# RMS norms of a two-layer diffusion step with token sums on TensorE instead of VectorE

### Which function is being tuned?

```python
def rmsnorm(x, g):
    y = x * lax.rsqrt(jnp.mean(x * x, axis=-1, keepdims=True) + EPS)
    return y * g

# per layer, for 128 context tokens and 512 latent tokens of 1,024 channels
h = modulate(rmsnorm(x, norm1_g), shift1, scale1)
x = x + gate1 * token_mixers(h)          # attention, convolution, pooling, gated MLP
h2 = modulate(rmsnorm(x, norm2_g), shift2, scale2)
x = x + gate2 * expert_choice_ffn(h2)    # 16 experts
# after two layers
y = rmsnorm(x, final_g)
```

### What was edited?

The square of a chunk becomes the stationary operand of TensorE: for each of the five groups of 128 tokens (TT = 5) a product with one column of ones gives the sums with tokens on partitions, in one column per chunk. In the three norms at the start, after the experts and at the end, each chunk is summed this way; in the two mixer norms VectorE still adds seven chunks, and the eighth is summed beside them. VectorE reduces the columns; mean, root and reciprocal work on 128x5 elements; six products with the identity spread the result over all partitions in PSUM, from where VectorE multiplies.

```diff
+        inv = small[:, 66:66 + TT]
+        token_sums = PS[2][:, 0, HALF:HALF + TT * KC].rearrange("p (t k) -> p t k", t=TT)
+        inv_rows = PS[2][:, :, 0:HALF]
...
-            def norm_sum(key):
-                pe.wait_ge(S["square_used"], ADD_AT[key] + KC - 1)
-                over_partitions(PS[2], rstd, columns("half"), S["norm_sum"])
+            def sum_squares(src, at):
+                for t in range(TT):
+                    last = (pe.matmul if t == TT - 1 else mm)(
+                        token_sums[:, t, at:at + 1], src[:, t * P:(t + 1) * P], ones[:, 0:1], start=True, stop=True)
+                return last
+            def sum_chunk(l, k):
+                pe.wait_ge(S["squared"], SQ_AT["in", l] + k + 1)
+                last = sum_squares(sq2[:, k % 2, 0:TOK], k)
+                last.then_inc(S["norm_sum"] if k == KC - 1 else S["square_summed"], 1)
+            def norm_sum_mixed(l):
+                pe.wait_ge(S["square_used"], ADD_AT["mix", l] + KC - 2)
+                sum_squares(rstd, 0)
+                pe.wait_ge(S["squared"], SQ_AT["mix", l] + KC)
+                sum_squares(sq2[:, (KC - 1) % 2, 0:TOK], 1).then_inc(S["norm_sum"], 1)
+            def spread_inv(key):
+                pe.wait_ge(S["inv_ready"], NORM_AT[key] + 1)
+                for t in range(TT):
+                    for b in range(2):
+                        t0, t1 = max(t * P, b * HALF), min((t + 1) * P, (b + 1) * HALF)
+                        if t0 < t1:
+                            last = pe.matmul(inv_rows[:, b, t0 - b * HALF:t1 - b * HALF],
+                                             inv[:, t:t + 1].broadcast_to([P, P]), ident[:, t0 - t * P:t1 - t * P],
+                                             start=True, stop=True)
+                last.then_inc(S["inv_spread"], 1)
...
                     ada_rows(0, 0, PS[0])
                     pe.wait_ge(start_in, 16 * 2)
-                    norm_sum(("in", 0))
+                    for k in range(KC):
+                        sum_chunk(0, k)
                     ada_turn(0, 0, PS[0], ada_row)
+                    spread_inv(("in", 0))
                     ada_rows(0, 1, PS[1])
...
                 next_ada(("rows", 0))
-                norm_sum(("mix", l))
-                next_ada(("turn", 0), ("rows", 1), ("turn", 1), ("rows", 2))
+                norm_sum_mixed(l)
+                next_ada(("turn", 0))
+                spread_inv(("mix", l))
+                next_ada(("rows", 1), ("turn", 1), ("rows", 2))
...
                     last.then_inc(S["ffn_turned"], 1)
+                    if k:
+                        sum_chunk(l + 1, k - 1)
                 assert not pending
-                norm_sum(("in", l + 1))
+                sum_chunk(l + 1, KC - 1)
+                spread_inv(("in", l + 1))
...
             def square(key, k, src, n):
-                if k >= 3:
-                    sc.wait_ge(S["square_used"], ADD_AT[key] + k - 2)
-                dst = sq2[:, k % 2, 0:n] if k else rstd[:, 0:n]
+                if key[0] == "in":
+                    if k >= 2:
+                        sc.wait_ge(S["square_summed"], (KC - 1) * key[1] + k - 1)
+                    dst = sq2[:, k % 2, 0:n]
+                else:
+                    if k >= 3:
+                        sc.wait_ge(S["square_used"], ADD_AT[key] + k - 2)
+                    dst = sq2[:, k % 2, 0:n] if k else rstd[:, 0:n]
...
                 v.wait_ge(S["norm_sum"], NORM_AT[key] + 1)
-                inc(v.tensor_scalar(rstd[:, 0:TOK].rearrange("p (b t) -> p b t", b=2), PS[2][:, :, 0:HALF],
-                                    1.0 / D, EPS, ALU.mult, ALU.add), "var_ready")
+                columns = KC if key[0] == "in" else 2
+                link(v.tensor_reduce(inv, token_sums[:, :, 0:columns], AX, ALU.add))
+                inc(v.tensor_scalar(inv, inv, 1.0 / D, EPS, ALU.mult, ALU.add), "var_ready")
                 v.wait_ge(S["root_ready"], roots)
-                link(v.reciprocal(rstd[:, 0:TOK], rstd[:, 0:TOK]))
+                v.reciprocal(inv, inv).then_inc(S["inv_ready"], 1)
+                v.wait_ge(S["inv_spread"], NORM_AT[key] + 1)
...
-                    v.tensor_tensor(h[:, k, :], x[:, k, :], rstd[:, 0:TOK], ALU.mult).then_inc(S["xr_ready"], 1)
+                    v.tensor_tensor(by_half(h[:, k, :]), by_half(x[:, k, :]), inv_rows, ALU.mult).then_inc(S["xr_ready"], 1)
...
-                    for k in range(1, KC):
-                        add_square(("in", 0), k, TOK)
...
-                add_square(("mix", l), KC - 1, TOK)
...
-                    if k >= 2:
-                        add_square(("in", l + 1), k - 1, TOK)
...
-                add_square(("in", l + 1), KC - 1, TOK)
```

More of the change, by code:

```diff
@@ L117 @@
     _sq += BC if _key[0] == "conv" else KC
-    _add += (BC if _key[0] == "conv" else KC) - 1
+    _add += {"in": 0, "conv": BC - 1, "mix": KC - 2}[_key[0]]
     if _key[0] != "conv":
@@ L268, in step_kernel @@
         names = """x_stored x_back params_in cache_in ffn_zeroed dve_step pool_step
-            squared square_used norm_sum var_ready root_ready xr_ready h_ready ada_rows ada_row_in ada_turned ada_part_in ada_half mod_sum mod_ready
+            squared square_used square_summed norm_sum var_ready root_ready inv_ready inv_spread xr_ready h_ready ada_rows ada_row_in ada_turned ada_part_in ada_half mod_sum mod_ready
             tile_done conv_sig conv_in pool_in u_ready zv_ready q_in k_in v_in
@@ L871, in layer @@
                     ada_parts_in(0, 0, PS[0])
-                    root(1, rstd[:, 0:TOK])
+                    root(1, inv)
                     ada_rows_in(0, 1, PS[1], ada_row)
@@ L1009, in layer @@
                     ada_rows_in(l + 1, 0, PS[1], ada_row_next)
-                root(3 * l + 3, rstd[:, 0:TOK])
+                root(3 * l + 3, inv)
                 if l + 1 < LAYERS:
@@ L1076, in layer @@
                     square(("in", l + 1), k, x[:, k, :], TOK)
-                root(3 * l + 4, rstd[:, 0:TOK])
+                root(3 * l + 4, inv)
             for l in range(LAYERS):
@@ L1094, in inverse_root, with by_half @@
                 v.wait_ge(S["norm_sum"], NORM_AT[key] + 1)
-                inc(v.tensor_scalar(rstd[:, 0:TOK].rearrange("p (b t) -> p b t", b=2), PS[2][:, :, 0:HALF],
-                                    1.0 / D, EPS, ALU.mult, ALU.add), "var_ready")
+                columns = KC if key[0] == "in" else 2
+                link(v.tensor_reduce(inv, token_sums[:, :, 0:columns], AX, ALU.add))
+                inc(v.tensor_scalar(inv, inv, 1.0 / D, EPS, ALU.mult, ALU.add), "var_ready")
                 v.wait_ge(S["root_ready"], roots)
-                link(v.reciprocal(rstd[:, 0:TOK], rstd[:, 0:TOK]))
+                v.reciprocal(inv, inv).then_inc(S["inv_ready"], 1)
+                v.wait_ge(S["inv_spread"], NORM_AT[key] + 1)
+            def by_half(ap):
+                return ap.rearrange("p (b t) -> p b t", b=2)
             def normalise(key, roots):
@@ L1371, in _ @@
             for k in range(KC):
-                v.scalar_tensor_tensor(h[:, k, :], x[:, k, :], con("final_g", KC)[:, k:k + 1], rstd[:, 0:TOK],
+                v.scalar_tensor_tensor(by_half(h[:, k, :]), by_half(x[:, k, :]), con("final_g", KC)[:, k:k + 1], inv_rows,
                                        ALU.mult, ALU.mult).then_inc(out_ready, 1)
```

### What did one profiled run look like?

How to read it: one execution, slowest core, us unless ns; L and a number is a source line. 1 busy time by engine, 2 the same in 40 slices (tenths; PEclk the granted TensorE clock), 3 DMA queues, 4 the chain that set the end, 5 groups by cost and what they waited for, 6 DMA issues and landing times.

```text
span 3114.8 us, 70485 instructions
## 1 busy us (share of the span) xinstructions
PE 2841.2 (91%) x32596; PEld 2073.9 (67%) x32596; DVE 894.6 (29%) x1503; ACT 497.3 (16%) x862; POOL 316.6 (10%) x322
## 2 busy tenths in 40 slices
PE   6999999999997899999879999999999968999995
PEld 3555577666653788888745456666666548888884
DVE  3963222322115111111169432223321241111113
ACT  3012022332003000000020110233310120000001
POOL 0240000000000011111104110000000001111110
PEclk9999999999998999999989999999999979999997
DMA  7222301012126999999852221011120249999995
GB/s 320 108 115 108 123 30 60 30 57 77 66 81 247 330 403 405 405 405 406 323 202 108 90 92 57 30 60 59 55 88 27 98 160 363 406 404 404 403 405 214
DMA packets 59362, 609.03 MB, mean 196 GB/s; under 512 B 7344, under 2 KB 7344, under 8 KB 25072
## 3 DMA queue, kind: packets, MB, share of 16 engines
q1 hardware_dynamic: 38736, 550.52, 43.8%
q0 software_dynamic: 11520, 24.78, 3.3%
q10 hardware_dynamic: 8992, 32.11, 2.7%
HBM read 577.49 MB, written 29.88 MB: 195 GB/s over the span
## 4 chain that ended last, share of the span: by engine, by line
PE 67%; DMA 22%; DVE 8%; issue 2%; ACT 0%; SPq 0%; POOL 0%; DVEq 0%; ACTq 0%
PE ps L344 56%; DMA ring<-in_w_exp 19%; DVE region_b L1148 4%; PE ps L579 2%; PE ps L552 1%; PE ps L562 1%; DMA ring<-in_w_mix 1%; PE ps L633 1%; PE ps L616 1%; PE ps L723 1%; DVE rstd L1090 1%; DVE rstd L1098 1%; DMA region_b<-h_rows,rstd 0%; PE ps L494 0%; PE ps L554 0%
## 5 line engine op out<-in xcount | busy, mean ns | idle before, releaser
L344 PE MATMUL ps<-hT,ring 128*128 128x320 f32 (+2 forms) x3600 | 1022.8, 442 | 23.8 <-ACT hT L833 13.4
L344 PE MATMUL ps<-region_r,ring 128*64 128x80 f32 x24192 | 898.5, 235 | 101.3 <-DMA ring<-in_w_exp 77.1
L344 PEld LDWEIGHTS ps<-region_r,ring 128*64 128x64 f32 x24192 | 869.0, 138 | 135.6 <-issue 73.9
L344 PEld LDWEIGHTS ps<-hT,ring 128*128 128x128 f32 x3600 | 612.3, 192 | 386.1 <-issue 244.7
L344 PE MATMUL ps<-region_b,ring 128*128 128x320 f32 (+2 forms) x896 | 257.5, 439 | 3.4 <-DMA ring<-in_w_mix 3.4
L1148 DVE SCALAR_TENSOR_TENSOR region_b<-region_b,params 128x655 f32<-128x655 f32 x240 | 243.9, 1016 | 8.5
L344 PEld LDWEIGHTS ps<-region_b,ring 128*128 128x128 f32 x896 | 159.3, 191 | 75.5 <-issue 23.3
L1458 POOL DMA_INDIRECT region_b<-h_rows,rstd x68 | 62.6, 921 | 897.5 <-PE ps L732 564.0
L344 PE MATMUL ps<-region_x,ring 128*128 128x512 f32 (+1 forms) x480 | 139.4, 449 | 3.8 <-DVE region_x L1273 3.8
L1064 ACT ACTIVATE region_r<-ps 128x320 f32<-128x320 f32 x64 | 28.0, 437 | 646.0 <-PE ps L752 646.0
L1328 DVE COPY region_r<-ps 128x320 f32<-128x320 f32 x64 | 31.5, 491 | 341.1 <-PE ps L752 341.1
(11 more groups left out here) (196 smaller groups left out, 2135.0 us busy)
## 6 DMA issues: line engine op xcount, KB each, us to landing
ring<-in_w_exp SPq DMA_DIRECT2D x180, 2048.0 KB, 11.2
ring<-in_w_mix SPq DMA_DIRECT2D x62, 2048.0 KB, 8.9
ring<-in_w_first SPq DMA_DIRECT2D x8, 2048.0 KB, 9.5
ring<-in_w_ada SPq DMA_DIRECT2D x6, 2048.0 KB, 10.0
ring<-in_w_last SPq DMA_DIRECT2D x4, 2048.0 KB, 10.5
x_store<-region_m ACTq DMA_DIRECT2D x2, 2560.0 KB, 9.6
ffn_rows<-region_r ACTq DMA_DIRECT2D x4, 1280.0 KB, 15.5
region_m<-x_store ACTq DMA_DIRECT2D x2, 2560.0 KB, 10.5
```

Of the source, the lines that this page charges most:

```text
L344: ins = pe.matmul(*args, **kw)
```

### How fast was the old version?

| What | Before |
|---|---|
| Time, median of three runs | 3121.44 us (3117.95 to 3121.9) |
| Profiled execution: time, span | 3116.62 us, 3114.8 us |
| TensorE (PE) busy | 2841.2 us, 91% |
| VectorE (DVE) busy | 894.6 us, 29% |
| ScalarE (ACT) busy | 497.3 us, 16% |
| Mean granted TensorE clock | 0.97 of full speed |
| Chain that ended last | PE 67%, DMA 22%, DVE 8% |

### Faster or slower?

Run time stayed within half a per cent, up by 0.45%.

The kernel became slower: the ratio to the kernel before is 1.0045, with a 95% interval of 1.0031 to 1.0059; the median of seven runs is 3134.08 us (3124.47 to 3138.01), that of the kernel before, beside it, 3117.95 us. The profiled executions span 3135.5 us after and 3114.8 us before.

A forecast was written before the change was run, and what follows sets the result against it. Five short stretches, about 100 of 3,114.8 us, have a norm on the path that sets the end. High clock throughout gave 3108 us, low 3150 us; a clock rising midway gains about 3 us, 3118 us, range 3104 to 3140 us.

The forecast's parts named there:

- The step that failed: the clock: In the changed stretches: denser TensorE work makes the clock rise midway, about 3 us gained, 3118 us.
- The rival that came true: Both loops: one-column products keep the clock low and TensorE paces them, about 3140 us; chance of slower 0.33.
- the prediction's own sum for the lower clock: Low clock throughout: loops and start cost about 40 us against 9 us gained, 3150 us.
- A round of a loop at the lower clock: Loop after the experts: TensorE needs 1.33 + 2.5 = 3.8 us a round against 2.03 us, 14 us lost per loop.
- At the start the sums were to end 2 to 12 us later: At the start: TensorE's chunk sums end some 2 to 12 us later than VectorE's additions.
- A tail at the lower clock: Norm tails: 6.7 us with the last chunk in place of 8.44 us, 1.7 us gained per norm.
- as forecast in kind: First mixer norm: part of the gain ends in waits for conditioning and its weights.
- The reciprocal of 4.15 us: Norm tails: root and reciprocal of 4.15 us go; four small operations take about 1.2 us, by a 0.19 us reciprocal.
- the spreading: Norm tails: six products in two passes each, 3.0 us at the lower clock, about half at the higher.
- priced 1.9 us: Loop round at the higher clock: TensorE needs 0.66 + 1.25 = 1.9 us against 2.03 us, nothing lost.

### Why was the prediction wrong?

**The main cause.** The kernel became 0.45% slower because the sums of squares that moved to TensorE need ten weight loads of 128 columns per chunk, and TensorE ran them at 1.2 GHz, 0.21 us each. A round of the loops after the experts grew from 2.03 to 3.09 us, and at the start the first product of the mixers came at 55.6 us in place of 43.4 us. With these sums given back to VectorE and the rest of the change kept, the kernel took 3111.4 us in place of 3134.1 us. By the times about 10 of these 22.7 us lie at the start and 12 in the two loops after the experts, as a kernel with the sums given back at the start alone took 3121.1 us; the traces show 7 us at the start and 12 us in the loops with their tails, and leave 4 us unlocated.

**The step that failed: the clock.** The forecast was no difference that counts, 3118 us, since TensorE, being denser, would bring its clock up midway in each stretch. It did not. In the first loop and its tail TensorE was busy for 28.44 of 31 us at a granted clock of 0.50, and at the start 17 us of loads back to back kept the duration of the lower clock, 0.21 us. The argument had been a row of the kernel before, in the second loop, in which ten transposes ran at the higher clock (1.31 us) after a dense stretch of transposes; that was taken for a matter of density. The first loop of the same trace spoke against it. There ten transposes, after a like stretch, took 2.40 us, and the granted clock was 0.50 through the whole loop:

```profile
1557.56 2.40 PE L797 MATMUL ps<-consts,region_x 128*128 128x128 f32 x10 [2.40 <-DMA region_x<-ffn_rows]
```

What raised the clock in the loops was to stream 94 columns in place of one, with all loads alike. The loops then came to 2.4 GHz (loads of 0.12 us, a granted clock of 0.81 over loop and tail), and a kernel in which VectorE adds at the start and TensorE sums in the loops fell from 3121.1 to 3104.7 us. With one column in the loops and the sums in the same PSUM bank as the wide ones, the clock stayed at 0.50 there. At the start the runs do not show what decides the clock.

**The rival that came true.** The prediction named one-column products that keep the clock low, with TensorE pacing both loops, at about 3140 us. That is what happened, at 3134 us. That the number came so close is in part luck: the prediction's own sum for the lower clock was 3150 us, and its terms missed in part.

**How the terms for the lower clock measured.**
- A round of a loop at the lower clock was priced at 3.8 us, by adding 1.33 us of transposes to 2.5 us of sums. It measured 3.09 us: the loads of both follow each other without a gap, 15 loads of 0.206 us, where a row of two loads had been read as 0.25 us each. A loop lost 7 to 8 us, not 14.
- At the start the sums were to end 2 to 12 us later than VectorE's additions. They ended 11.8 us later (37.47 against 25.69 us), at the far end of that range. The first product of the mixers came 12.3 us later, as the conditioning products waited behind sums and spreading.
- A tail at the lower clock was priced as a gain of 1.7 us. It gained 3.5 and 3.1 us after the loops. The price took the old tail at 8.44 us, from the end of VectorE's additions of squares; from the last addition to the residual it was 10.6 and 10.2 us, the last two additions of squares included, and the new one 7.1 us. The second mixer norm gained 1.1 us, and the first, as forecast in kind, nothing that lasted: there the first multiplication came 2.2 us sooner, but ScalarE began to modulate only after the next product of the conditioning had been copied, and the top-8 search was 0.2 us later.

**What was right.** The reciprocal of 4.15 us did turn into one of 0.19 us, the spreading cost 2.93 us at the lower clock (priced 3.0 us), and where 94 columns had brought the clock up the loops cost about what VectorE had needed: 1.98 us a round, priced 1.9 us, against 2.03 us.

**On the loads.** The Trainium skill, page "TensorE: Matmul & The Clock Gate", section "LDWEIGHTS (loading the stationary operand)", counts a load by the columns of the stationary operand and puts it at their number divided by 1.2, in ns; for 128 columns that is an estimate of 107 ns. The traces agree at the higher clock, where, with 94 columns at the start, ten loads of a chunk took 1.12 us, 0.11 us each; at the lower clock a load took 0.21 us.

### What carries over to other kernels?

In this kernel a product whose stationary operand is the data cost its weight load however few columns it streamed: a chunk of sums took 2.13 us with one column and with 94. In float32 it paid the load twice, ten loads for five products. Count loads, not columns, before a reduction moves to TensorE. Price such a stretch at the clock that the same stretch is granted now, and do not count on density alone to raise it: here the loads of the new work ran at 1.2 GHz while TensorE was busy nearly all the time. And look at what stands behind the new work in TensorE's order: at the start, weights whose slot came free at a later product let the mixers begin 4.7 us later than before the change even with the sums given back. The change can pay: with VectorE's additions at the start and 94 columns in the loops the kernel took 3104.7 us, 0.9955 of the kernel before (0.9937 to 0.9973), though part of that may lie in the experts' stages, which differ by several us from profile to profile.

### What was not expected of the hardware?

Streaming 94 columns in place of one beside each load cost nothing at the lower clock: a chunk of ten loads took 2.13 us with either at the start. In the loops, where transposes stand between the sums, the wide products brought the clock up. At the start, with the sums alone, one profiled execution stayed at the lower clock for 17 us with 94 columns, and another was at the higher from the first chunk on, after the same conditioning products. What decides it there stays open.
